# Gate and up projections of a four-FFN decoder kernel by seven block products for each pair of tiles

## The chip, the core and the metric

The kernel runs on one core of one Trainium2 chip. The metric is the device time of one execution in microseconds (us). PE is TensorE, PEld its weight loads, DVE is VectorE, ACT is ScalarE, POOL is GpSimd, SP is SyncE, which only issues transfers here.

## The reference

Two layers of a decoder over 520 token columns (512 of a prompt, 8 of single-token samples), all in float32. Each layer is: half an FFN, a mixer (mLSTM in layer 0, gated delta rule in layer 1), cross attention, half an FFN. So there are four FFNs, and each is this, with `D_MODEL` = 1024 and `D_FF` = 2816:

```python
def swiglu(h, w_gate, w_up, w_down):
    return (jax.nn.silu(h @ w_gate) * (h @ w_up)) @ w_down
...
        x = x + FFN_RES * swiglu(rms_norm(x, P['g_ffn1'][layer]), P['ffn1_w_gate'][layer],
                                 P['ffn1_w_up'][layer], P['ffn1_w_down'][layer])
```

## The kernel before

**Tiles.** Activations lie transposed in SBUF: 128 features on the partitions, 520 tokens along the free axis, so x is 8 chunks of 128x520. A float32 product is made from three matmuls of half-width floats: every operand is split into a high part (a rounding copy) and a low part (the rest), and high*high, high*low and low*high are added up in PSUM (lines 436 to 438 in `pe_unit`). A matmul has 128x128 weights and 260 token columns, so a weight tile of 1024x128, called a unit, is 8 chunks x 2 token halves x 3 = 48 matmuls.

**Phases.** The program is a list of phases, each with its units. An FFN is a gate-and-up phase of 44 units (gate and up in turn) and a down phase of 16 units of 66 matmuls. The gate-and-up phases are called FF10, FF20, FF11 and FF21 here, in the order in which they run. FF20 and FF21 follow the output projection of an attention (a phase of kind "out"), FF11 follows a down phase, FF10 follows the set-up. The loops run over groups of four units (`Fori` in `pe_phase`, `act_phase`, `dve_phase`, `sp_phase`).

**Work beside the matmuls.** Every engine takes its instructions in the order written, and semaphores order the engines among each other. For each unit SP issues the load of the weights to one of four buffers `raw` (`sp_phase`, line 503); ACT copies them to `w_hi` once the matmuls that used that buffer are done (`act_split`, line 525); DVE makes `w_lo` from the difference (`dve_split`, line 531). DVE takes the finished sums from PSUM and multiplies them by R, the root-mean-square factor of the tokens (lines 686 and 689); ACT makes the silu (line 598); DVE multiplies gate and up and splits the product to `hid_hi` and `hid_lo` (lines 692 to 694). POOL has nothing to do in these phases but a power for R at their start.

**Between the phases.** While a phase that updates x runs, ACT and DVE split each finished chunk of x (`act_chunk`, `dve_chunk`, lines 549 to 566), ACT squares it, and POOL adds the squares (`pool_chunks`, line 573). The next phase starts its first unit chunk by chunk as they come (`xg_ready`). Then TensorE sums the squares over the partitions (`pe_norm_tok`), DVE and POOL make the factor, and TensorE spreads it over the partitions (`pe_norm_bc`).

## Time and profile before

| | us |
|---|---|
| time, median of 3 runs | 2777.98 |
| lowest and highest run | 2776.93, 2783.21 |
| span of the profiled execution, first to last instruction | 2779.5 |

The four gate-and-up phases take 1027.6 us of the span. Read first how busy each engine is, then the chain that ended last, then each phase by itself: what TensorE does in it, and what the other engines still have to spare. Busy times of overlapping matmuls count once. A duration in a row is from the issue of an instruction to its end; where an engine's instructions follow without a gap, the next one starts a little before the last has ended.

### The profile page before, as it was taken

Reading aid. Unit: us, or ns where it says so; the run is one execution under the profiler, and the core shown is the slowest. Engines: PE = TensorE matmul, PEld = TensorE weight load, DVE = VectorE, ACT = ScalarE, POOL = GpSimd, SP = SyncE. Lnnn points to the kernel's source line nnn. Section 1 sums busy time; section 2 is a strip of 40 time slices with the busy share of each in tenths; the row PEclk is TensorE's granted clock in tenths of the full one; section 3 lists DMA queues with packets and bytes.
Section 4 is the critical chain, followed back from the end, with each engine's and each line's share of the span. In section 5 each row is a group of like instructions: output and inputs, shape, how many; then the busy total and the mean of one; then the engine's idle time right before and its main releaser. Section 6 shows DMA issues by size and latency. Waiting matters only on the chain.

```text
span 2779.5 us, 49878 instructions
## 1 busy us (share of the span) xinstructions
PE 2699.7 (97%) x21474; PEld 2591.4 (93%) x21474; DVE 1301.7 (47%) x2086; ACT 894.0 (32%) x1127; POOL 196.2 (7%) x171
## 2 busy tenths in 40 slices
PE   7999999999989999999999999999899989999999
PEld 7999999887876999999999999999797977999998
DVE  5444334335484444433444423678435673444422
ACT  4333222134233333322222222443424342333322
POOL 2000000011010100000000000001221000100000
PEclk9999999999999999999999999999999999999999
DMA  4333324222484233332233332223215582333331
GB/s 124 91 91 102 94 77 121 54 77 68 124 270 147 77 94 94 93 105 79 81 92 91 105 94 75 63 69 90 62 43 144 170 267 87 91 91 91 105 94 52
DMA packets 476867, 280.69 MB, mean 101 GB/s; under 512 B 24940, under 2 KB 465005, under 8 KB 476707
## 3 DMA queue, kind: packets, MB, share of 16 engines
q1 hardware_dynamic: 449720, 230.83, 29.4%
q0 software_dynamic: 8704, 33.56, 3.3%
q10 hardware_dynamic: 18314, 14.45, 1.6%
q8 instruction: 98, 1.61, 0.2%
q14 instruction: 31, 0.25, 0.0%
HBM read 261.31 MB, written 17.69 MB: 100 GB/s over the span
## 4 chain that ended last, share of the span: by engine, by line
PE 86%; DVE 6%; issue 3%; ACT 3%; DMA 1%; POOL 1%; ACTq 0%; SPq 0%; DVEq 0%; POOLq 0%
PE ACC L436 24%; PE ACC L437 24%; PE ACC L438 24%; PE ACC L1133 2%; PE M L2219 1%; DVE w_lo L531 1%; DMA raw<-in_xa_w_k 1%; ACT w_hi L525 1%; PE ACC L2219 1%; DVE cache L1234 1%; PE M L1487 1%; DVE w_lo L546 1%; PE M L2381 1%; PE M L1562 1%; PE M L1516 1%
## 5 line engine op out<-in xcount | busy, mean ns | idle before, releaser
L436 PE MATMUL ACC<-xg_hi,w_hi 128*128 128x260 f32 x3968 | 1130.2, 285 | 11.3 <-DVE w_lo L907 7.6
L437 PE MATMUL ACC<-xg_lo,w_hi 128*128 128x260 f32 x3968 | 1124.2, 283 | 0.0
L438 PE MATMUL ACC<-xg_hi,w_lo 128*128 128x260 f32 x3968 | 1123.6, 283 | 0.0
L531 DVE TENSOR_TENSOR w_lo<-raw,w_hi 128x1024 fp32r<-128x1024 f32 (+1 forms) x326 | 421.9, 1294 | 975.9 <-ACT w_hi L525 975.6
L436 PEld LDWEIGHTS ACC<-xg_hi,w_hi 128*128 128x128 f32 x3968 | 750.5, 189 | 13.1 <-issue 8.5
L437 PEld LDWEIGHTS ACC<-xg_lo,w_hi 128*128 128x128 f32 x3968 | 751.1, 189 | 0.0
L438 PEld LDWEIGHTS ACC<-xg_hi,w_lo 128*128 128x128 f32 x3968 | 751.1, 189 | 0.0
L525 ACT ACTIVATE w_hi<-raw 128x1024 fp32r<-128x1024 f32 (+1 forms) x326 | 363.4, 1115 | 1161.8 <-PE ACC L438 1143.6
L437 PE MATMUL ACC<-hid_lo,w_hi 128*128 128x260 f32 x1408 | 399.3, 284 | 0.0
L436 PE MATMUL ACC<-hid_hi,w_hi 128*128 128x260 f32 x1408 | 398.2, 283 | 0.0
L438 PE MATMUL ACC<-hid_hi,w_lo 128*128 128x260 f32 x1408 | 398.0, 283 | 0.0
L436 PEld LDWEIGHTS ACC<-hid_hi,w_hi 128*128 128x128 f32 x1408 | 265.3, 188 | 0.0
L438 PEld LDWEIGHTS ACC<-hid_hi,w_lo 128*128 128x128 f32 x1408 | 265.0, 188 | 0.0
L437 PEld LDWEIGHTS ACC<-hid_lo,w_hi 128*128 128x128 f32 x1408 | 264.6, 188 | 0.0
L573 POOL TENSOR_TENSOR ssq<-ssq,sq 128x520 f32<-128x520 f32 x56 | 77.4, 1383 | 1406.1 <-ACT sq L561 1395.2
L546 DVE TENSOR_TENSOR w_lo<-raw,w_hi 128x1024 fp32r<-128x1024 f32 (+1 forms) x48 | 62.0, 1291 | 115.3 <-ACT w_hi L543 115.2
L543 ACT ACTIVATE w_hi<-raw 128x1024 fp32r<-128x1024 f32 (+1 forms) x48 | 53.4, 1113 | 164.7 <-PE ACC L438 164.6
L598 ACT ACTIVATE tmp<-tmp 128x520 f32<-128x520 f32 x88 | 56.2, 639 | 145.2 <-DVE tmp L686 145.2
L436 PE MATMUL ACC<-memg_hi,w_hi 128*128 128x256 f32 x256 | 75.5, 295 | 12.2 <-DVE kT L721 8.5
L553 ACT ACTIVATE xg_hi<-x,cols 128x520 fp32r<-128x520 f32 x56 | 40.9, 731 | 115.0 <-DVE x L699 115.0
L565 DVE SCALAR_TENSOR_TENSOR xg_lo<-x,cols,xg_hi 128x520 fp32r<-128x520 f32 x64 | 54.0, 849 | 46.3 <-ACT xg_hi L553 44.7
L436 PE MATMUL ACC<-q_hi,w_hi 128*128 128x260 f32 x256 | 72.6, 284 | 1.1 <-DVE q_lo L1296 1.1
(556 smaller groups left out, 3262.1 us busy)
## 6 DMA issues: line engine op xcount, KB each, us to landing
raw<-in_ffn_w_gate SPq DMA_DIRECT2D x88, 512.0 KB, 3.8
raw<-in_ffn_w_up SPq DMA_DIRECT2D x88, 512.0 KB, 3.8
raw<-in_ffn_w_down SPq DMA_DIRECT2D x64, 704.0 KB, 4.6
cache<-in_cache_mem_k POOLq DMA_DIRECT2D x16, 1024.0 KB, 8.8
cache<-in_cache_mem_v POOLq DMA_DIRECT2D x16, 1024.0 KB, 8.2
raw<-in_gd_w_in SPq DMA_DIRECT2D x32, 512.0 KB, 4.2
raw<-in_ml_w_in SPq DMA_DIRECT2D x24, 512.0 KB, 3.9
raw<-in_xa_w_q SPq DMA_DIRECT2D x16, 512.0 KB, 4.4
```

The source lines that it names most:

```text
L436: pe.matmul(out, wh, hi[:, k0 + k, m], start=begin, stop=False)
L437: pe.matmul(out, wh, lo[:, k0 + k, m], start=False, stop=False)
L438: mm = pe.matmul(out, wl, hi[:, k0 + k, m], start=False, stop=end)
L525: act.activation(w_hi[:, j % 2, 0:n], raw[:, (j + d) % 4, 0:n], ACT.Copy).then_inc(w_hi_done, 1)
L531: dve.tensor_tensor(w_lo[:, j % 2, 0:n], raw[:, (j + d) % 4, 0:n], w_hi[:, j % 2, 0:n].bitcast(F32), ALU.subtract).then_inc(w_split, 1)
L543: eng.activation(w_hi[:, s, 0:n], raw[:, j - 2, 0:n], ACT.Copy).then_inc(w_hi_done, 1)
L546: eng.tensor_tensor(w_lo[:, s, 0:n], raw[:, j - 2, 0:n], w_hi[:, s, 0:n].bitcast(F32), ALU.subtract).then_inc(w_split, 1)
L565: dve.scalar_tensor_tensor(xg_lo[:, c, :], x[:, c, :], gcol(gain, c), xg_hi[:, c, :].bitcast(F32), ALU.mult, ALU.subtract).then_inc(xg_rea ...
L573: pool.tensor_tensor(ssq[:], ssq[:], sq[:, c % 2, :], ALU.add).then_inc(ssq_added, 1)
L598: act.activation(tmp[:, 1, 0:T], tmp[:, 0, 0:T], ACT.Silu).then_inc(silu_done, 1)
L1133: mm = pe.matmul(to, pd[:, m * XH + h, b * NS:(b + 1) * NS], cache[:, slot, m, c], start=False, stop=b == NS - 1 and m == MT - 1 and h % 2 ...
L2219: gd_pe.done(self.heads(g, lambda h, q: pe.matmul(out(g)[:, q], lhs(h), rhs(h), start=True, stop=True)), name, c, g)
```

## The change

In the gate-and-up phases the 1024x256 weights of two neighbouring tiles of the gate (or of the up) projection are a pair. Weights are cut to 2x2 blocks (two halves of the 1024 features, two tiles), tokens to two halves, and the 2x2 product is made with seven block products instead of eight, each 4 chunks x 3 matmuls of 260 columns. There are 22 pairs for each phase, even ones of the gate, odd ones of the up projection. The products are named 1 to 7. 1, 2 and 4 take blocks of the weights, 5, 6, 3 and 7 take sums of blocks (`total`, on POOL), and 5, 6, 7 and 4 take sums of token blocks (T1 to T4, made by DVE and ACT as x is finished). Products add up in PSUM in a fixed order, and partial sums are taken out in between by ACT (`keep_part`) and DVE (`c11`, `c12`, `c22`, `c21`). TensorE's order in a pair u is 1, 5, 2, then 4 of pair u-1, then 6, 3, 7; the last pair of a phase has 2 behind 7, and 4 of the last pair ends the phase. Weights are loaded 1 MB at a time to two buffers. Each of a pair's seven weight operands is split by ACT (`high`) and DVE (`low`) into a place of its own, 512 elements per partition; a place is free again when the product of the same name of the pair before is done (for 4: two pairs before). `hid` is kept in float32 and split to high and low part, 22 tiles of it, when the phase ends. ACT, DVE, POOL and SP run the 22 pairs written out, TensorE in a loop.

The diff, cut to its core:

```diff
-        def pool_chunks(pool, res):
+        def pool_chunks(pool, res, gu=None):
             for c in range(1, KC):
+                if gu is not None and c == (KC - 1 if res > 0 else 1):
+                    Q.pool_first(pool, gu)
                 pool.wait_ge(sq_done, KC * res + c + 1)
                 if c > 1:
                     pool.wait_ge(ssq_added, (KC - 1) * res + c - 1)
                 pool.tensor_tensor(ssq[:], ssq[:], sq[:, c % 2, :], ALU.add).then_inc(ssq_added, 1)
+            if gu is not None:
+                Q.pool_second(pool, gu)
             pool.wait_ge(nrm_ms, res + 1)
...
-                if ph.kind == "gateup" and j % 2 == 0:
-                    dve.tensor_tensor(halves(tmp[:, 0, 0:T]), acc_of(pair), halves(R[:]), ALU.mult).then_inc(acc_free, 1)
-                elif ph.kind == "gateup":
-                    n = i * 2 + j // 2
...
-                    own.link(dve.tensor_tensor(tmp[:, 2, 0:T], tmp[:, 1, 0:T], tmp[:, 2, 0:T], ALU.mult))
-                    own.link(dve.tensor_copy(hid_hi[:, bass.ds(n, 1), :].rearrange("p o t -> p (o t)"), tmp[:, 2, 0:T]))
-                    dve.tensor_tensor(hid_lo[:, bass.ds(n, 1), :].rearrange("p o t -> p (o t)"), tmp[:, 2, 0:T],
-                                      hid_hi[:, bass.ds(n, 1), :].rearrange("p o t -> p (o t)").bitcast(F32),
-                                      ALU.subtract).then_inc(hid_ready, 1)
-                elif ph.res is not None:
+                if ph.res is not None:
...
+        class Quads:
...
+            ORDER, FIRST, LAST = "1542637", "1526374", "1546372"
+            PE_ORDER = "1524637"
...
+            def bank(self, u, name):
+                a = (ACC[:, 0], ACC[:, 1], ACC[:, 2]) if u % 2 == 0 else (M[:, 2], ACC[:, 3], M[:, 3])
+                return a[{"2": 0, "1": 1, "6": 1, "7": 1, "4": 1, "5": 2, "3": 2}[name]][:, 0:TH]
...
+            def product(self, pe, u, name, x=None):
+                w, out = self.slot(u, name), self.bank(u, name)
+                for k in range(4):
+                    if x:
+                        x(k)
+                    hi, lo = self.operand(name, k)
+                    pe.matmul(out, w[:, 0, k], hi, start=k == 0 and name in "152", stop=False, skip_group_check=True)
+                    pe.matmul(out, w[:, 0, k], lo, start=False, stop=False, skip_group_check=True)
+                    mm = pe.matmul(out, w[:, 1, k], hi, start=False, stop=k == 3, skip_group_check=True)
+                mm.then_inc(q_mm, 1)
+            def pe_first(self, pe, ph):
...
+                pe.wait_ge(q_split, self.split(f, 0, "6"))
+                pe.wait_ge(q_snap, self.snapped(f, 0, 1))
+                self.product(pe, 0, "6", t(4))
+                pe_norm_tok(pe, r)
+                pe.wait_ge(q_split, self.split(f, 0, "3"))
+                pe.wait_ge(q_snap, self.snapped(f, 0, 2))
+                self.product(pe, 0, "3")
+                pe.wait_ge(q_split, self.split(f, 0, "7"))
+                pe.wait_ge(q_snap, self.snapped(f, 0, 3))
+                self.product(pe, 0, "7")
+                pe_norm_bc(pe, r)
...
+            def pe_pair(self, pe, f, u, i=None):
...
+                split("1")
+                if u >= 2:
+                    pe.wait_ge(q_post, n(self.post(f, u - 2, "21"), 8))
+                self.product(pe, u, "1")
+                split("5")
+                self.product(pe, u, "5")
+                if u < NP - 1:
+                    second()
+                pe.wait_ge(q_post, n(self.post(f, u - 1, "22"), 8))
+                self.product(pe, u - 1, "4")
+                split("6")
+                snapped(1)
+                self.product(pe, u, "6")
+                split("3")
+                snapped(2)
+                self.product(pe, u, "3")
+                split("7")
+                snapped(3)
+                self.product(pe, u, "7")
+                if u == NP - 1:
+                    second()
...
+            def high(self, act, ph, u, name):
+                f, prev = ph.ff, self.before(ph)
+                if name in self.SUM:
+                    act.wait_ge(q_sum, self.summed(f, u, name))
+                else:
+                    self.raw_wait(act, f, u)
+                if name == "4" and u >= 2:
+                    act.wait_ge(q_mm, self.made(f, u - 2, "4"))
+                elif name != "4" and u >= 1:
+                    act.wait_ge(q_mm, self.made(f, u - 1, name))
+                elif prev is not None and name in "15":
+                    act.wait_ge(w_split, prev.u0 + prev.units)
+                    act.wait_ge(mm_done, prev.u0 + prev.units - 1)
+                elif prev is not None:
+                    act.wait_ge(mm_done, prev.u0 + prev.units)
+                elif name == "4":
+                    su_pe.wait(act, "x", TB - 1)
+                act.activation(self.slot(u, name)[:, 0], self.source(u, name), ACT.Copy).then_inc(q_high, 1)
+            def low(self, dve, ph, u, name):
+                dve.wait_ge(q_high, self.split(ph.ff, u, name))
+                w = self.slot(u, name)
+                dve.tensor_tensor(w[:, 1], self.source(u, name), w[:, 0].bitcast(F32), ALU.subtract).then_inc(q_split, 1)
...
+            def act_chunk(self, act, ph, c, ready):
...
+                self.act_x(act, ph, c)
+                if last:
+                    self.high(act, gu, 0, "6")
...
+                elif last:
+                    for n in range(4, 8):
+                        self.act_t(act, f, n)
+                self.act_square(act, c, ph.res)
+                if last:
+                    for name in "374":
+                        self.high(act, gu, 0, name)
+            def dve_chunk(self, dve, ph, c):
...
+                for n in ([c - 4] if ph.kind == "out" else range(4 if last else 0)):
+                    if n == 0 or ph.kind == "out":
+                        dve.wait_ge(acc_free, ph.t0 + c + 1)
+                    self.dve_t23(dve, ph, f, n)
+                    if ph.kind == "out":
+                        self.dve_x(dve, ph, c)
+                    self.dve_t4(dve, ph, f, n)
+                    if last and n == (3 if ph.kind == "out" else 0):
+                        self.low(dve, gu, 0, "6")
+                    self.dve_t(dve, f, 4 + n)
...
+            def keep_part(self, act, f, u, n):
+                name = {1: "1", 2: "5", 3: "6"}[n]
+                act.wait_ge(q_mm, self.made(f, u, name))
+                if f > 0 or u > 0 or n > 1:
+                    act.wait_ge(t_ready, 8 * f + 8)
+                act.activation(snap[:, u % 2, n - 1], self.bank(u, name), ACT.Copy).then_inc(q_snap, 1)
...
+            def act(self, act, ph):
...
+                for u in range(NP - 1):
+                    if u > 0:
+                        self.high(act, ph, u, "7")
+                    self.keep_part(act, f, u, 1)
+                    self.high(act, ph, u + 1, "1")
+                    self.keep_part(act, f, u, 2)
+                    self.high(act, ph, u + 1, "5")
+                    if u % 2:
+                        self.silu(act, f, u - 1, 0)
+                    self.high(act, ph, u + 1, "4")
+                    self.high(act, ph, u + 1, "2")
+                    if u % 2:
+                        self.silu(act, f, u - 1, 1)
+                    self.keep_part(act, f, u, 3)
+                    self.high(act, ph, u + 1, "6")
+                    self.high(act, ph, u + 1, "3")
...
+            def c21(self, dve, f, u):
+                dve.wait_ge(q_mm, self.made(f, u, "4"))
+                dve.tensor_tensor(self.to(u, 1)[:, 0:TH], self.bank(u, "4"), self.scale(u, 1)[:, 0:TH], ALU.mult).then_inc(q_post, 1)
...
+            def full1(self, dve, f, u):
+                self.scaled_wait(dve, f, u, 0)
+                dve.wait_ge(q_post, self.post(f, u, "11" if u == NP - 1 else "12"))
+                y = self.to(u, 0)
+                dve.tensor_tensor(y, y, self.scale(u, 0), ALU.mult).then_inc(q_hid if u % 2 else q_gate, 1)
+            def dve(self, dve, own, ph):
...
+                for u in range(NP - 1):
+                    if u > 0:
+                        self.c22(dve, f, u - 1)
+                        self.low(dve, ph, u, "7")
+                        if u % 2:
+                            self.half2(dve, f, u - 1)
+                    self.low(dve, ph, u + 1, "1")
+                    self.low(dve, ph, u + 1, "5")
+                    if u == 0:
+                        dve.wait_ge(ssq_added, (KC - 1) * (r + 1))
+                    self.low(dve, ph, u + 1, "4")
+                    self.c11(dve, f, u)
+                    if u > 0:
+                        if u % 2 == 0:
+                            self.half2(dve, f, u - 1)
+                        self.c21(dve, f, u - 1)
+                    self.low(dve, ph, u + 1, "2")
+                    if u == 0:
+                        dve_mean(dve, r)
+                    self.low(dve, ph, u + 1, "6")
+                    self.c12(dve, f, u)
+                    self.low(dve, ph, u + 1, "3")
+                    if u == 0:
+                        dve_spread(dve, own, r)
+                    self.full1(dve, f, u)
...
+            def total(self, pool, f, u, name):
+                if name == "5":
+                    self.raw_wait(pool, f, u)
+                if u > 0:
+                    pool.wait_ge(q_split, self.split(f, u - 1, name))
+                if name in "63":
+                    pool.wait_ge(q_sum, self.summed(f, u, "5" if name == "6" else "6"))
+                q = lambda n: self.quarter(u, n)
+                a, b, op = {"5": (q("21"), q("22"), ALU.add), "6": (wS[:, 0], q("11"), ALU.subtract),
+                            "3": (wS[:, 1], q("12"), ALU.subtract), "7": (q("11"), q("21"), ALU.subtract)}[name]
+                pool.tensor_tensor(wS[:, self.SUM[name]], a, b, op).then_inc(q_sum, 1)
+            def pool_second(self, pool, ph):
...
+                self.total(pool, ph.ff, 0, "7")
+                self.total(pool, ph.ff, 1, "5")
...
+            def pool(self, pool, ph):
+                f = ph.ff
+                for u in range(NP):
+                    if u < NP - 1:
+                        for name in "637":
+                            self.total(pool, f, u + 1, name)
+                    if u % 2:
+                        self.ranged(pool, f, u - 1, 0)
+                    if u < NP - 2:
+                        self.total(pool, f, u + 2, "5")
+                    if u % 2:
+                        self.ranged(pool, f, u - 1, 1)
...
```

## Rows read from the trace of the kernel before

**Rows 1.** The page: busy us of the engines; chain that ended last, by engine.

```profile
PE 2699.7 (97%) x21474; PEld 2591.4 (93%) x21474; DVE 1301.7 (47%) x2086; ACT 894.0 (32%) x1127; POOL 196.2 (7%) x171
...
PE 86%; DVE 6%; issue 3%; ACT 3%; DMA 1%; POOL 1%; ACTq 0%; SPq 0%; DVEq 0%; POOLq 0%
```

**Rows 2.** Gate-and-up phases: busy us PE PEld DVE ACT POOL, clock, DMA share, GB/s.

```profile
948.30:1203.30 255.00, 254.59 (x2134) 254.18 (x2134) 121.41 (x155) 87.95 (x88) 2.78 (x3) 1.00 0.32 93
1330.40:1587.40 257.00, 256.61 (x2135) 256.20 (x2134) 121.37 (x155) 62.22 (x68) 2.53 (x2) 1.00 0.32 92
2381.50:2636.60 255.10, 254.69 (x2135) 254.28 (x2134) 121.41 (x155) 87.95 (x88) 2.86 (x3) 1.00 0.32 93
21.70:282.20 260.50, 259.05 (x2132) 258.66 (x2133) 128.44 (x160) 90.22 (x92) 8.41 (x6) 0.99 0.32 92
```

**Rows 3.** Timeline of TensorE: start us, duration us, instruction; 24 matmuls apart.

```profile
1000.06 0.28 PE L436 MATMUL ACC<-xg_hi,w_hi 128*128 128x260 f32 x1
...
1002.92 0.28 PE L436 MATMUL ACC<-xg_hi,w_hi 128*128 128x260 f32 x1
```

**Rows 4.** Groups by line and shape: busy us, mean ns, idle before, its cause.

```profile
L531 DVE TENSOR_TENSOR w_lo<-raw,w_hi 128x1024 fp32r<-128x1024 f32 x270 | 330.9, 1225 | 675.0 <-ACT w_hi L525 674.7
L525 ACT ACTIVATE w_hi<-raw 128x1024 fp32r<-128x1024 f32 x270 | 286.1, 1060 | 879.8 <-PE ACC L438 861.6 <-DMA raw<-in_xa_w_k 15.7 <-DVE tails L1874 2.3
...
L692 DVE TENSOR_TENSOR tmp<-tmp 128x520 f32<-128x520 f32 x88 | 61.6, 700 | 9.9
...
L598 ACT ACTIVATE tmp<-tmp 128x520 f32<-128x520 f32 x88 | 56.2, 639 | 145.2 <-DVE tmp L686 145.2
...
L553 ACT ACTIVATE xg_hi<-x,cols 128x520 fp32r<-128x520 f32 x56 | 40.9, 731 | 115.0 <-DVE x L699 115.0
```

**Rows 5.** Timeline of hand-overs: TensorE, ScalarE, VectorE; then VectorE to TensorE.

```profile
1330.43 0.28 PE L436 MATMUL ACC<-xg_hi,w_hi 128*128 128x260 f32 x1
...
1330.69 1.06 ACT L543 ACTIVATE w_hi<-raw 128x1024 fp32r<-128x1024 f32 x1 [6.89 <-PE ACC L438]
...
1331.79 1.23 DVE L546 TENSOR_TENSOR w_lo<-raw,w_hi 128x1024 fp32r<-128x1024 f32 x1 [6.72 <-ACT w_hi L543]
...
796.30 0.42 DVE L721 COPY kT<-ACC 128x256 f32<-128x256 f32 x1
...
796.83 0.19 PEld L436 LDWEIGHTS ACC<-memg_hi,w_hi 128*128 128x128 f32 x1 [2.89 <-DVE w_lo L531]
```

**Rows 6.** Timeline of VectorE and GpSimd in the set-up, both at work.

```profile
19.38 2.08 DVE L907 TENSOR_TENSOR w_lo<-raw,w_hi 128x1024 fp32r<-128x1024 f32 x1
...
21.39 1.79 DVE L565 SCALAR_TENSOR_TENSOR xg_lo<-x,cols,xg_hi 128x520 fp32r<-128x520 f32 x1
...
18.82 1.56 POOL L573 TENSOR_TENSOR ssq<-ssq,sq 128x520 f32<-128x520 f32 x1
...
20.57 2.05 POOL L573 TENSOR_TENSOR ssq<-ssq,sq 128x520 f32<-128x520 f32 x1 [0.19 <-ACT sq L898]
```

**Rows 7.** Timeline: GpSimd beside a VectorE instruction that reads PSUM, and GpSimd alone.

```profile
1985.31 1.16 POOL L2854 TENSOR_TENSOR rr<-NT,level 128x512 f32<-128x512 f32 x1
...
1985.10 0.69 DVE L2743 TENSOR_TENSOR XT<-XT,M 128x512 f32<-128x512 f32 x1 [2.05 <-PE M L2219]
...
1303.92 1.36 POOL L573 TENSOR_TENSOR ssq<-ssq,sq 128x520 f32<-128x520 f32 x1 [14.54 <-ACT sq L561]
```

**Rows 8.** Stretches around idle times of TensorE, columns as in rows 2.

```profile
21.00:25.00 4.00, 3.28 (x15) 3.31 (x16) 4.00 (x4) 3.15 (x7) 3.71 (x3) 0.50 0.44 131
25.00:30.00 5.00, 4.41 (x29) 4.20 (x28) 5.00 (x4) 3.49 (x5) 4.21 (x3) 0.79 0.00 0
...
794.00:798.00 4.00, 1.28 (x12) 1.17 (x11) 2.82 (x4) 2.11 (x2) 0.00 (x0) 1.00 0.77 216
```

**Rows 9.** The page, DMA issues: count, KB each, median us to landing.

```profile
raw<-in_ffn_w_gate SPq DMA_DIRECT2D x88, 512.0 KB, 3.8
...
raw<-in_ffn_w_down SPq DMA_DIRECT2D x64, 704.0 KB, 4.6
```

545 lines of the change are left out of this document (478 added, 67 removed).

## The prediction

> **What bounds the kernel now.** I read three views, in this order. The page first: TensorE is busy 97% of the span, VectorE 47%, ScalarE 32%, GpSimd 7%, and 86% of the chain that ended last is TensorE's own work [rows 1]. Then the four gate-and-up phases one by one: in 255 to 260 us TensorE is idle for 0.4 us (1.5 in the first), at a clock of 1.00, with VectorE busy for 121 us and GpSimd for 3 [rows 2]. Then the pace inside a phase: 24 matmuls take 2.86 us, so one takes 0.119 [rows 3]. 44 units of 48 matmuls at that pace make 251.7 us; the other 3.3 of FF20's 255.0 are the norm's small matmuls and their wait. So here a matmul left out is time won, for as long as the other engines can feed TensorE faster than now. The question is whether they can.
>
> **The change, part by part.**
>
> Matmuls. A pair has 7 x 12 = 84 matmuls instead of 96: 1.43 us for each product, 10.0 for a pair instead of 11.44. 22 pairs in four phases save 88 x 1.43 = 126 us. This is certain if nothing waits.
>
> Work of the others, per pair of 10.0 us. Durations of 1024 and 520 elements [rows 4] give, on the line through them, 0.69 us for VectorE on 512 elements, 0.63 for ScalarE on 512 and 0.42 on 260. VectorE's 256 columns from PSUM took 0.42 [rows 5]. ScalarE has 7 high parts, 3 saved sums and a silu for every second pair twice: 7 x 0.63 + 3 x 0.42 + 0.64 = 6.3 us. VectorE has 7 low parts, 4 sums from PSUM and two scalings: 7 x 0.69 + 4 x 0.42 + 0.43 + 0.70 = 7.6, less some 0.08 for each that follows another without a gap, 6.6. GpSimd has four sums of weight blocks, 1.16 each if they go like its 512-element row, and one scaling of 520 at 1.36 [rows 7]: 6.0. Each fits into 10.0. Weights: 512 KB land in 3.8 us and 704 in 4.6 [rows 9], so 1 MB in about 5.9 by the same line (an estimate), every 10.0 us. A buffer is free when the low part of product 2 is made, about 11 us before ScalarE first needs the next contents: hidden, with 5 us to spare.
>
> The port. In the set-up VectorE and GpSimd worked at once, each on two SBUF operands. A low part that takes 1.23 alone [rows 4] took 2.08; GpSimd's sum, 1.36 alone [rows 7], took 2.05 [rows 6]. They went in turns: the sum issued at 20.57 got going when the low part let go at 21.4 and ended at 22.62, and VectorE's next, issued at 21.39, ended at 23.18, that is 0.76 after about 22.4. So GpSimd keeps VectorE out for about 1.05 of its 1.36 us, and 0.9 for a sum of 512. VectorE's instruction with one operand in PSUM was not held up, 0.69 beside a GpSimd sum [rows 7]. Per pair GpSimd holds the port 4 x 0.9 + 1.05 = 4.65 us and VectorE's two-operand instructions 7 x 0.6 + 0.3 + 0.6 = 5.1: 9.75 of 10.0. That still fits, with VectorE late by a fraction of a pair.
>
> The steady pair, walked through. Count from the start of product 1 of an odd pair u. Hand-overs [rows 5]: TensorE to ScalarE 0.26, ScalarE to VectorE 0.04, VectorE to TensorE 0.11. Product 4 of u-1 stands fourth, so it runs from 4.30 to 5.73. ScalarE's next in line is the high part 4 of u+1, whose place that product frees: 5.99 to 6.63. VectorE is then still at the low part of 5 (its queue began with `c22` at 2.0, and three GpSimd turns held it up), so the low part of 4 goes 6.99 to 7.7, `c11` from 7.61, `c21` 7.96 to 8.40. ScalarE, with the high part of 2 done, waits for this `c21`, because the second silu of u-1 stands next in its queue: 8.43 to 9.08. Only then comes `keep_part` 3, which product 7 needs: 8.98 to 9.40. TensorE gets it at 9.55 instead of 8.60: a stall of **0.95 us**. In an even pair there is no silu: `keep_part` 3 follows product 6 directly, 7.42 to 7.84, against 8.60. There VectorE's `c22` of the pair before is done at 2.6 and product 4 wants it at 4.30. Nothing else comes near its limit. So every odd pair from 1 to 19 stalls: 10 x 0.95 = 9.5 us a phase. What standing fourth costs is in this: one place earlier the chain would begin 1.43 us earlier and the stall would be gone, with `c22` still in time by 0.3.
>
> The start of a phase after an "out" phase (FF20, FF21). Count from the end of the last old matmul. x is updated on VectorE by 0.95, the last chunk's high part on ScalarE by 1.72 [rows 4, 5]. Then come VectorE's token sums (about 0.45 each, done by 3.4), ScalarE's high part of them (780 elements, 0.86, by 4.3), the square (4.85), GpSimd's addition of it (held up by VectorE until 5.2, done at 6.5), GpSimd's sum for product 7, which the code puts behind that addition (until 8.05), the high parts of 7 and 4 (9.3), and only behind these in ScalarE's queue `keep_part` 1 (9.6). Product 6 waits for that and starts at 9.7 instead of 4.30: 5.4 us. Pair 1 loses about 0.8 more, its product 2 waiting for `c22` of pair 0, behind the spreading of R.
>
> FF11 follows a down phase. There the four token sums of the last chunk are made one after the other, VectorE, ScalarE, VectorE, 3.0 us each; the last is done at 14.4, and the same tail puts product 6 at 18.8: 14.5 us, and 0.8.
>
> FF10. The same queues from 14.9 us on, with GpSimd in turns with VectorE throughout, put product 6 of pair 0 at about 48 us, with three products done. From there 151 products at 1.44, the norm 2.4, the stalls 9.5 + 0.8 and the two items below (2.3 + 0.5) give 282 as the phase's end. Now it ends at 282.2 [rows 2].
>
> The clock. After 15 us without matmuls the granted clock was 0.50, and 0.79 on the mean of the next 5 us: about 5.4 us at 1.2 instead of 2.4 GHz, some 2.3 to 2.7 us lost; 2.7 us without matmuls left it at 1.00 [rows 8]. For the gap of 5.4 us I take 2.0 (bounds 0 and 2.7), for 14.5 us 2.3. The stalls of 0.95 are shorter than the harmless one.
>
> The end of a phase. 22 tiles of `hid` are split at 0.55 us each on ScalarE and 0.62 on VectorE, while the down phase uses one every 0.72. VectorE gets to tile 10 at 19.05, TensorE wants it at 18.6 (from product 1 of the last pair): 0.5 us. GpSimd's port is free by then.
>
> Sum. FF20: 154 x 1.432 = 220.6, norm 2.4, odd stalls 9.5, start 5.4 + 0.8 + 2.0, end 0.5: 241.2 for 255.0, so 13.8 less. FF21: 13.9 less. FF11, at its own pace 1% slower: 222.4 + 2.4 + 9.5 + 14.5 + 0.8 + 2.3 + 0.5 = 252.4 for 257.0, 4.6 less. FF10: about 0.5 less. Together 33 us off 2779.5, which makes 2746.5; the median lies 1.5 below that span: **2745 us**. Bounds of the unknown: if GpSimd's sums over strided blocks take 1.36 like the 520-element row, the odd stall grows to about 1.3 (14 us more); if the two engines don't disturb each other, it is 0.6 (14 us less); the clock, 8 us less or 2 more; FF10's start, 5 either way. That is 2720 to 2765 for this case.
>
> **A rule against it.** The rows show turns of about 1.05 us. The Trainium skill, page "SBUF — State Buffer", section "Who interferes with whom", says that a VectorE instruction with two SBUF inputs and a GpSimd instruction that reads SBUF exclude each other for the whole instruction. The trace agrees that they take turns, though GpSimd's turn was shorter than its duration. By the rule to the letter the port is full and the second rival below decides.
>
> **The rivals.**
>
> (a) The queues don't cross as I walked them, and TensorE runs through: no odd stall gives 38 us more, 2707; no late start either gives 2660. For it: every engine's sum is under 7.6 of 10.0. Against it: the order of ScalarE's queue is in the code, and each step in the chain to `keep_part` has a row.
>
> (b) VectorE becomes the bound, so the kernel gets **slower**. Place: VectorE's queue, which waits for GpSimd at five of its instructions in each pair. If it never finds the port free, a pair takes its 6.6 us and GpSimd's 4.65 on top, with little to overlap: about 11.4. Then a phase is 22 x 11.4 = 250.8 where the sum has 230.1, 20.7 more, and 83 in all: 2828. It turns from gain to loss when a pair takes 10.8 on the mean, since the 33 us are 0.37 for each of 88 pairs and my walk has 10.46. For it: 9.75 of 10.0 is nearly full. Against it: VectorE idles in my walk (2 us before the high part of 4), and GpSimd can use just that time.
>
> (c) Steady stalls and starts are both somewhat worse than walked, say 1.3 a stall and 8 us a start: 2765 to 2790, about no change.
>
> **How the numbers follow.** The forecast has 0.48, (a) 0.18, (b) 0.24, (c) 0.10. Not more than 0.2% apart, 5.6 us, is what a measurement can hardly tell from no change. (c) splits into 0.03 faster, 0.05 same, 0.02 slower. Faster 0.69, same 0.05, slower 0.26. Leaving out the far part of (a) and half of (b), the range is 2700 to 2805.
>
> **What would show it.** Right: TensorE's granted clock dips only at phase starts; the waits list `keep_part` before product 7 in odd pairs, ten times a phase, just under 1 us each; one long wait before product 6 of each phase, 5 to 15 us; GpSimd sums of 512 elements stretched from 1.16 to about 2. Wrong: waits of TensorE for low parts (`low`) inside steady pairs would be (b); no waits at product 7 would be (a); GpSimd sums far above 1.16 without VectorE beside them would move the whole sum.

## The result: slower by 1.4%

The changed kernel takes 2820.01 us (median of 4 runs, 2815.25 to 2824.65) beside 2780.6 for the kernel before (median of 4): a ratio of 1.0137, interval 1.0117 to 1.0157. The forecast was 2745, the range ended at 2805. The profiled run has a span of 2813.5 us, 34.0 more than the 2779.5 before.

The page of the changed kernel: its busy line, the granted clock in 40 slices, and the chain that ended last by engine.

```profile
PE 2616.4 (93%) x20418; PEld 2501.0 (89%) x20418; DVE 1846.6 (66%) x2798; ACT 1140.6 (41%) x1910; POOL 870.8 (31%) x611
...
PEclk7999999999999999999899999999999999899999
...
PE 59%; DVE 22%; issue 10%; ACT 4%; POOL 2%; DMA 1%; ACTq 0%; SPq 0%; POOLq 0%; DVEq 0%
```

Set beside [rows 1], TensorE has the 1056 matmuls less that were promised (21474 to 20418) and is busy for 83 us less; but its share of the last chain fell from 86% to 59%, and VectorE's rose from 6% to 22%. The time that was saved is idle time now. The four gate-and-up phases, in the order FF10, FF20, FF11, FF21, up to the first matmul on `hid` (columns as in [rows 2]; FF20 and FF21 are counted from the last matmul of the phase before, 3 us ahead of their first product, the other two from their first product):

```profile
20.19:295.69 275.50, 235.25 (x1868) 232.84 (x1869) 249.95 (x316) 139.82 (x267) 175.69 (x115) 0.94 0.28 87
955.50:1219.23 263.73, 238.81 (x1871) 236.20 (x1870) 239.12 (x298) 133.81 (x257) 173.09 (x113) 0.95 0.30 91
1346.17:1612.34 266.17, 235.11 (x1870) 232.73 (x1869) 242.83 (x307) 133.09 (x255) 167.22 (x109) 0.94 0.29 90
2406.00:2669.74 263.74, 238.83 (x1870) 236.15 (x1870) 238.99 (x298) 133.87 (x257) 172.94 (x113) 0.95 0.29 91
```

FF20 takes 263.7 us for the 255.0 of [rows 2], FF11 266.2 for 257.0, FF21 263.7 for 255.1, and FF10 ends 13.5 later than before. That makes 40.0; between FF10 and FF20 the kernel gains some 6 back, which leaves the 34. In all four VectorE is busy for no less time than TensorE (239 to 250 us, where [rows 2] had 121 to 128), and GpSimd for 167 to 176 where it had 3 to 8.

The largest of TensorE's waits in this kernel (us in total, times, longest):

```profile
PE ACC L1059 <- ACT snap L1350: 90.9, 38, 21.7
```

And two of them in FF20 on TensorE's timeline, each ahead of product 7 of an odd pair:

```profile
1038.23 0.39 PE L1059 MATMUL ACC<-T_hi,wq 128*128 128x260 f32 x1 [1.81 <-ACT snap L1350]
...
1083.45 0.39 PE L1059 MATMUL ACC<-T_hi,wq 128*128 128x260 f32 x1 [1.83 <-ACT snap L1350]
```

L1350 is `keep_part`. 36 of the 38 waits are steady ones, nine in each phase; the other two, the 21.7 us among them, stand before product 6 of FF10 and FF11. The stalls stand just where they were forecast, before product 7 in each odd pair. But from the last matmul of product 3 to the first of product 7 they cost 1.16 to 1.17 us in four of the steady odd pairs of FF20 (3 to 19) and 1.95 to 1.99 in five, not 0.95. Nine stalls lie at 1014.7, 1036.1, ... 1194.0, so two pairs take (1194.0 - 1014.7) / 8 = 22.41 us. Before they took 22.9, and the forecast was 21.0.

What stretched VectorE's instructions shows in the groups by line (busy us, mean ns, idle before):

```profile
L1158 DVE TENSOR_TENSOR wq<-wS,wq 128x512 fp32r<-128x512 f32 x352 | 491.0, 1395 | 53.0 <-ACT wq L1153 52.8
L1158 DVE TENSOR_TENSOR wq<-wraw,wq 128x512 fp32r<-128x512 f32 x264 | 245.3, 930 | 20.7 <-ACT wq L1153 20.4
L1530 POOL TENSOR_TENSOR wS<-wraw 128x512 f32<-128x512 f32 x176 | 275.9, 1569 | 107.2 <-DVE wq L1158 100.4 <-DMA wraw<-in_ffn_w_gate 5.3 <-PE ACC L479 1.5
```

And in one stretch of the timelines of GpSimd and VectorE in FF20:

```profile
1190.10 1.43 POOL L1530 TENSOR_TENSOR wS<-wraw 128x512 f32<-128x512 f32 x1 [0.63 <-DVE wq L1158]
1191.50 1.76 POOL L1550 TENSOR_TENSOR sq<-sq,R 128x520 f32<-128x520 f32 x1
...
1188.58 1.44 DVE L1158 TENSOR_TENSOR wq<-wS,wq 128x512 fp32r<-128x512 f32 x1
1189.95 0.42 DVE L1459 TENSOR_TENSOR sq<-sq,R 128x260 f32<-128x260 f32 x1
1190.29 1.79 DVE L1158 TENSOR_TENSOR wq<-wraw,wq 128x512 fp32r<-128x512 f32 x1
1192.01 1.80 DVE L1158 TENSOR_TENSOR wq<-wS,wq 128x512 fp32r<-128x512 f32 x1
1193.73 0.68 DVE L1158 TENSOR_TENSOR wq<-wraw,wq 128x512 fp32r<-128x512 f32 x1
```

A low part (L1158) takes 0.68 us when nothing is in its way, as the last row does. Beside a GpSimd sum (L1530) or scaling (L1550) it takes 1.8: begun at 1190.29, it ends at 1192.08, 0.55 after the sum's end at 1191.53. The idle time in brackets shows why they meet so regularly: a sum goes into the block that a low part has just been made from, so the end of a low part releases it. GpSimd had been idle for 0.63 us, and the sum begins 0.08 after that end (1188.58 + 1.44 = 1190.02, and 1190.10), while VectorE goes on with its next instructions. Of 352 sums 304 wait for a low part.

VectorE over eight times two pairs (1014.7 to 1194.0), and all waits of ScalarE from 990 to 1200 us:

```profile
1014.70:1194.00 179.30, 167.98 (x1346) 166.34 (x1345) 169.74 (x207) 89.84 (x176) 122.62 (x81) 0.97 0.30 94
...
ACT wq L1153 <- PE ACC L1061: 54.6, 46, 2.0
ACT snap L1350 <- PE ACC L1061: 25.1, 37, 1.9
ACT sq L1357 <- DVE sq L1443: 21.7, 10, 2.7
ACT snap L1350 <- PE M L1061: 4.9, 9, 0.5
```

VectorE is busy for 95% of the time. ScalarE waits for TensorE and, at the silu (L1357), for c21 (L1443), but never for a sum: GpSimd's own pace is not what holds the steady pairs up.

### The profile page after: what moved, and what is told of

Read it like the earlier page. It is cut to its first block, busy times and chain, and to the rows that moved or that the text cites. A ratio compares the mean times of both kernels' runs of the same rounds, so it can differ in the third digit from the quotient of the medians.

```text
span 2813.5 us, 50263 instructions
## 1 busy us (share of the span) xinstructions
PE 2616.4 (93%) x20418; PEld 2501.0 (89%) x20418; DVE 1846.6 (66%) x2798; ACT 1140.6 (41%) x1910; POOL 870.8 (31%) x611
## 4 chain that ended last, share of the span: by engine, by line
PE 59%; DVE 22%; issue 10%; ACT 4%; POOL 2%; DMA 1%; ACTq 0%; SPq 0%; POOLq 0%; DVEq 0%
PE ACC L477 11%; PE ACC L479 11%; PE ACC L478 11%; DVE wq L1158 10%; PE ACC L1059 4%; PE ACC L1061 4%; PE ACC L1060 4%; PE ACC L1764 2%; PE M L2850 1%; DVE w_lo L574 1%; ACT w_hi L568 1%; DMA raw<-in_xa_w_k 1%; PE ACC L2850 1%; POOL wS L1530 1%; DVE sq L1465 1%
## 5 line engine op out<-in xcount | busy, mean ns | idle before, releaser
L1158 DVE TENSOR_TENSOR wq<-wS,wq 128x512 fp32r<-128x512 f32 x352 | 491.0, 1395 | 53.0 <-ACT wq L1153 52.8
L574 DVE TENSOR_TENSOR w_lo<-raw,w_hi 128x1024 fp32r<-128x1024 f32 (+1 forms) x158 | 216.9, 1373 | 455.9 <-ACT w_hi L568 455.5
L1059 PE MATMUL ACC<-T_hi,wq 128*128 128x260 f32 x1232 | 360.5, 293 | 113.6 <-ACT snap L1350 90.9
L1061 PE MATMUL ACC<-T_hi,wq 128*128 128x260 f32 x1232 | 356.6, 289 | 0.0
L1060 PE MATMUL ACC<-T_lo,wq 128*128 128x260 f32 x1232 | 356.5, 289 | 0.0
L1059 PEld LDWEIGHTS ACC<-T_hi,wq 128*128 128x128 f32 x1232 | 240.3, 195 | 123.0 <-ACT snap L1350 61.9
L477 PE MATMUL ACC<-xg_hi,w_hi 128*128 128x260 f32 x1152 | 332.1, 288 | 4.4 <-DVE tmp L749 3.1
L478 PE MATMUL ACC<-xg_lo,w_hi 128*128 128x260 f32 x1152 | 327.1, 284 | 0.0
L479 PE MATMUL ACC<-xg_hi,w_lo 128*128 128x260 f32 x1152 | 327.0, 284 | 0.0
L1530 POOL TENSOR_TENSOR wS<-wS,wraw 128x512 f32<-128x512 f32 x176 | 260.8, 1482 | 159.5 <-DVE wq L1158 157.2
L1530 POOL TENSOR_TENSOR wS<-wraw 128x512 f32<-128x512 f32 x176 | 275.9, 1569 | 107.2 <-DVE wq L1158 100.4
L1158 DVE TENSOR_TENSOR wq<-wraw,wq 128x512 fp32r<-128x512 f32 x264 | 245.3, 930 | 20.7 <-ACT wq L1153 20.4
L1061 PEld LDWEIGHTS ACC<-T_hi,wq 128*128 128x128 f32 x1232 | 240.8, 195 | 0.0
```

Of the source, the lines that this page charges most:

```text
L477: pe.matmul(out, wh, xh, start=begin, stop=False)
L478: pe.matmul(out, wh, xl, start=False, stop=False)
L479: mm = pe.matmul(out, wl, xh, start=False, stop=end)
L574: dve.tensor_tensor(w_lo[:, j % 2, 0:n], raw[:, (j + d) % 4, 0:n], w_hi[:, j % 2, 0:n].bitcast(F32), ALU.subtract).then_inc(w_split, 1)
L1059: pe.matmul(out, w[:, 0, k], hi, start=k == 0 and name in "152", stop=False, skip_group_check=True)
L1060: pe.matmul(out, w[:, 0, k], lo, start=False, stop=False, skip_group_check=True)
```

## The experiments

Theory at the outset: the place of product 4 costs, through the chain c21, silu, `keep_part` 3, product 7. Rival (b) of the prediction: VectorE's queue is full, wherever the product stands. The ratios stand beside runs of the kernel before on the same chip, and are what is compared. "Two pairs" is the period of the steady stalls in FF20, or, where there are none, 168 matmuls at the mean pitch; "busy" is VectorE's busy time in it. The recorded expectations call the fourth place of product 4 "the move", and its third place the move undone.

| run | us | ratio to before, interval | two pairs, us | busy, us |
|---|---|---|---|---|
| the change | 2820.0 | 1.0137, 1.0117 to 1.0157 | 22.41 | 21.2 |
| e1_third | 2810.7 | 1.0126, 1.0101 to 1.0151 | 22.21 | 21.7 |
| e2_c21_early | 2829.1 | 1.0188, 1.0163 to 1.0214 | 22.75 | 22.5 |
| e3_small_sums | 2747.7 | 0.9891, 0.9868 to 0.9914 | 20.70 | 14.4 |
| e4_fill | 2812.1 | 1.0131, 1.0104 to 1.0158 | 22.25 | 21.8 |
| e5_vsums | 2758.2 | 0.9924, 0.9907 to 0.9940 | 20.70 | 19.3 |
| e6_vsums_third | 2757.4 | 0.9912, 0.9895 to 0.9928 | 20.70 | 19.6 |
| e8_vsums_third_start | 2757.0 | 0.9908, 0.9892 to 0.9925 | 20.70 | 19.6 |
| e10_start | 2814.6 | 1.0122, 1.0106 to 1.0139 | 22.46 | 21.5 |
| e9_vsums_c21 | 2737.4 | 0.9842, 0.9825 to 0.9858 | 20.17 | 19.3 |
| e11_best | 2733.7 | 0.9826, 0.9807 to 0.9846 | 20.17 | 19.3 |
| e12_half | 2792.0 | 1.0043, 1.0026 to 1.0060 | 21.76 | 18.5 |
| e15_third_free | 2733.9 | 0.9816, 0.9793 to 0.9838 | 20.16 | 19.4 |

**Product 4 third instead of fourth** (e1_third).

```diff
-    PE_ORDER = "1524637"
+    PE_ORDER = "1542637"
...
-                if u < NP - 1:
-                    second()
                 pe.wait_ge(q_post, n(self.post(f, u - 1, "22"), 8))
                 self.product(pe, u - 1, "4")
+                if u < NP - 1:
+                    second()
```

> Undoes the move alone: the last product of the pair before stands third among the next pair's, as its seven products are otherwise. Theory A (the place of the move is what costs): in an odd pair VectorE's c21 waits for that product, and silu, keep_part 3 and product 7 wait behind c21; one place earlier the chain begins 1.43 us earlier, so the 5 stalls of 1.17 us and 5 of 1.95 to 1.99 us in a phase fall to 0 and 0.5 us, and the stretches at half clock behind them go too. FF20 would take 263.7 - 14 - 8 = about 242 us, its steady odd pairs at most 0.6 us late; the whole kernel 2820 - 4 x 20 = about 2740 us (2725 to 2755). Theory B (VectorE and GpSimd in turns at the SBUF port bound the pair, wherever the product stands): the idle time goes to another product of the pair, FF20 stays at 260 to 265 us and the kernel at 2808 to 2825 us.

**Product 4 fourth, c21 ahead of low part 4 in odd pairs** (e2_c21_early).

```diff
-                    self.low(dve, ph, u + 1, "4")
+                    if u % 2 == 0:
+                        self.low(dve, ph, u + 1, "4")
                     self.c11(dve, f, u)
...
                         self.c21(dve, f, u - 1)
+                    if u % 2:
+                        self.low(dve, ph, u + 1, "4")
                     self.low(dve, ph, u + 1, "2")
```

> The move stays; in odd pairs VectorE does c11 and c21 before low part 4 of the next pair, not after it. Theory A (order in VectorE's queue behind the fourth place): c21 no longer stands behind a low part of 0.9 to 1.8 us, so the stall before product 7 falls from 1.17 and 1.97 us to at most 0.6 us, unless the fourth place itself, which ends at 5.73 us, then holds c21; 5 x 1.0 + 5 x 1.6 = 13 us a phase and most of the 8 us at half clock go: about 2820 - 4 x 17 = 2750 us (2735 to 2770). Theory B (turns at the port bound the pair): what low part 4 no longer delays there comes back at low part 2 or 6 and the kernel stays at 2808 to 2825 us.

Theory A falls in both. With the product third the ratio is that of the change within its error, and a stall of 1.5 us stays in each second pair; with c21 early it is half a per cent worse. One of the stalls of e1_third, 1.53 us from the last matmul of product 3, and a steady stretch of 8 x 2 pairs (columns as in [rows 2]):

```profile
1016.07 0.39 PE L1059 MATMUL ACC<-T_hi,wq 128*128 128x260 f32 x1 [1.37 <-ACT snap L1350]
...
1014.40:1192.10 177.70, 166.12 (x1347) 162.52 (x1345) 173.94 (x209) 91.60 (x176) 124.15 (x81) 1.00 0.30 95
```

And with c21 early, with one group of its low parts:

```profile
1020.50:1202.50 182.00, 168.84 (x1347) 166.62 (x1345) 180.32 (x209) 89.80 (x176) 122.86 (x81) 0.97 0.29 93
...
L1158 DVE TENSOR_TENSOR wq<-wraw,wq 128x512 fp32r<-128x512 f32 x264 | 306.6, 1174 | 7.6 <-ACT wq L1153 7.4
```

VectorE is busy for 173.9 of 177.7 us (98%) and 180.3 of 182.0 (99%). The chain was shortened, and the queue that it runs through turned out to be full. With c21 early the low parts from `wraw` are held up more: they took 1174 ns on the mean instead of 930, while those from `wS` hardly changed (1356 and 1395). Why this order makes them meet more of GpSimd's work was not followed.

**Sums of a quarter of the size** (e3_small_sums).

```diff
+                kk = slice(0, 4 if u == 0 else 1)
-                q = lambda n: self.quarter(u, n)
+                q = lambda n: self.quarter(u, n)[:, kk]
...
-                pool.tensor_tensor(wS[:, self.SUM[name]], a, b, op).then_inc(q_sum, 1)
+                pool.tensor_tensor(wS[:, self.SUM[name], kk], a, b, op).then_inc(q_sum, 1)
```

> Leaves out three quarters of GpSimd's sums of weight blocks from the second pair of each phase on: each sum is made for the first of the four row chunks only (128 elements a partition, not 512). Everything else is as in the changed kernel, the fourth place too. Theory A' (the stalls are longer than the forecast 0.95 us because sums hold VectorE's low parts up longer than I took): the low parts from wS fall from 1395 ns towards their time alone, 700 ns, the chain to c21 is 1.5 us or more shorter, the steady stalls are under 0.4 us and the halved stretches behind them gone: 2820 - 4 x 17 = about 2750 us (2735 to 2765). Theory C (the order alone sets the stall, the port does not): low parts get faster but the stalls of 1.17 us or more remain: 2800 to 2820 us.

```profile
L1158 DVE TENSOR_TENSOR wq<-wS,wq 128x512 fp32r<-128x512 f32 x352 | 274.0, 778 | 114.0 <-ACT wq L1153 113.2
...
998.80:1164.40 165.60, 163.51 (x1347) 161.88 (x1345) 114.86 (x209) 89.79 (x177) 60.47 (x80) 1.00 0.32 102
```

A' holds: the low parts from `wS` fall from 1395 to 778 ns, the stalls to 0.42, and the kernel is 2.4% faster than the change, at the fourth place and with every other instruction and wait unchanged. Two pairs take 20.70 us, where the runs further below that have no stall take 20.17: what GpSimd's sums do to VectorE is the whole of the steady loss but 0.5 us in two pairs.

**TensorE kept busy in part of the stall** (e4_fill).

```diff
+                if u % 2 and 1 < u < NP - 1:
+                    for _ in range(8):
+                        pe.matmul(M[:, 0, 0:TH], xg_hi[:, 0, 0:P], xg_hi[:, 0, 0:TH], start=True, stop=True, skip_group_check=True)
                 split("7")
                 snapped(3)
```

> Adds eight matmuls that nobody reads (8 x 0.119 = 0.95 us) before the wait of product 7 in the odd pairs 3 to 19, so that TensorE idles 0.2 and 1.0 us there instead of 1.17 and 1.97; the wait itself is unchanged. Theory D (the idle time of nearly 2 us is what lets the clock fall to half for the 3.2 to 3.4 us behind it): these stretches go, 4 or 5 a phase of 1.65 us each, 7 to 8 us; without them VectorE does not catch up, so the stalls are all of the longer kind, 5 x 0.8 = 4 us more; net 3 to 5 us a phase, 2800 to 2808 us. Rival E (the clock falls with or without idle time there): the stretches at half pitch stay and the kernel takes 2815 to 2825 us.

In the changed kernel some stalls were followed by matmuls at half pitch. Two short stretches of its trace, around the stall at 1036 and just behind it, and then the steady stretch of e4_fill:

```profile
1036.60:1039.10 2.50, 0.87 (x6) 0.88 (x7) 2.04 (x4) 1.84 (x4) 2.23 (x2) 0.93 0.00 0
1038.90:1042.30 3.40, 3.40 (x18) 3.40 (x18) 3.40 (x4) 0.95 (x2) 2.14 (x3) 0.52 0.86 257
```

```profile
1017.50:1195.50 178.00, 171.03 (x1411) 169.38 (x1410) 174.36 (x209) 89.79 (x176) 124.47 (x81) 1.00 0.30 95
```

The clock stays at 1.00 with the fillers, so D is right about its cause, and two pairs take 22.25 instead of 22.41. But D's gain of 12 to 20 us did not come: by the ratio the kernel gains nothing that can be told from none (1.0131 and 1.0137). So the half clock ran in time that TensorE would have spent waiting for VectorE.

**The sums made on VectorE itself** (e5_vsums), first with product 4 at the fourth place, then **at the third** (e6_vsums_third). The diff is cut; sums 3 and 7 and the second scaling move in the same way.

```diff
-                for u in range(NP):
-                    if u < NP - 1:
-                        for name in "637":
-                            self.total(pool, f, u + 1, name)
...
+                for name in "637":
+                    self.total(pool, f, 1, name)
...
                     self.low(dve, ph, u + 1, "2")
+                    if u < NP - 2:
...
+                        self.total(dve, f, u + 2, "5")
                     self.low(dve, ph, u + 1, "6")
                     self.c12(dve, f, u)
+                    if u % 2:
+                        self.ranged(dve, f, u - 1, 0)
+                    if u < NP - 2:
+                        self.total(dve, f, u + 2, "6")
```

> The fourth place stays. GpSimd's four sums of weight blocks (from pair 2 on) and its scaling of silu's result (up to pair 18) are done by VectorE, in its own queue, so GpSimd is idle in the steady pairs. Theory B' (VectorE's queue bounds the pair because a GpSimd sum takes more of VectorE's time, by holding its instructions up, than the sum would take on VectorE): the undo of the move takes 22.23 us for two pairs with VectorE busy for 98% of it, of which its own instructions make 2 x 6.6 = 13.2 us and the hold-ups by 10 GpSimd instructions 8.6, 0.86 each. Done on VectorE, 8 sums at 0.60 and 2 scalings at 0.61 make 6.0: 19.2 us, under TensorE's 20.0. Two pairs then take 20.0 to 20.8 us instead of 22.4, low parts take 0.7 us, and the kernel about 2820 - 38 x 2.0 = 2744 us (2725 to 2765), faster than the kernel before. Rival F (VectorE was bound by its own work or by latencies and GpSimd's help was worth having): 6 us more on VectorE make two pairs 25 us or more, and the kernel 2900 us or more.

> As the run with the sums on VectorE, and the pair's last product third among the next pair's. If VectorE is no longer the bound, the place decides now: the walk without hold-ups by GpSimd gave a stall of 0.6 us in each odd pair for the fourth place and none for the third, so this run is 10 x 0.6 x 4 = 24 us faster than the run with the sums on VectorE alone, about 2720 us. If VectorE's queue still bounds the pair, or the walk through it is wrong, both take the same time within 8 us.

Giving VectorE ten more instructions in two pairs takes 2.1% off the kernel and makes it faster than the one before. The groups of e5_vsums:

```profile
L1158 DVE TENSOR_TENSOR wq<-wS,wq 128x512 fp32r<-128x512 f32 x352 | 246.8, 701 | 26.4 <-ACT wq L1153 26.2
L1158 DVE TENSOR_TENSOR wq<-wraw,wq 128x512 fp32r<-128x512 f32 x264 | 183.6, 696 | 51.3 <-ACT wq L1153 51.1
L1544 DVE TENSOR_TENSOR wS<-wS,wraw 128x512 f32<-128x512 f32 x160 | 109.6, 685 | 0.0
```

And its steady stretch:

```profile
1000.60:1166.20 165.60, 163.51 (x1346) 161.87 (x1345) 154.54 (x289) 89.85 (x177) 0.00 (x0) 1.00 0.32 102
```

VectorE is busy for 154.5 / 8 = 19.3 us in two pairs. 8 sums at 0.60 and 2 scalings at 0.61 (their distances in the queue) are 6.0 of it, which leaves 13.3 for its own work; the prediction had 2 x 6.6 = 13.2. In the changed kernel it was busy for 169.7 / 8 = 21.2, so ten GpSimd instructions held it up for 7.9 us, 0.79 each, and 0.84 each in e1_third. In a queue as full as this one, an instruction on GpSimd costs VectorE more (0.8) than a sum made there (0.60).

The third place is no better than the fourth here (0.9912 and 0.9924). At the fourth, 0.42 us are lost before product 7 as `keep_part` 3 is late; at the third, 0.44 before product 4, which waits for c22 behind VectorE's new sum 3. So the expectation of 24 us for the place fell.

**The order in VectorE's queue, with GpSimd out of the way**: c21 ahead of low part 4 at the fourth place (e9_vsums_c21); sum 3 behind c22 at the third (e15_third_free). The edit of e9_vsums_c21 to e5_vsums is that of e2_c21_early; this is the edit of e15_third_free, beside e6_vsums_third:

```diff
                     if u > 0:
+                        self.total(dve, f, u + 1, "3")
                         self.total(dve, f, u + 1, "7")
...
-                    if u < NP - 2:
-                        self.total(dve, f, u + 2, "3")
```

> The run with the sums on VectorE (20.70 us for two pairs, 0.42 us of stall before product 7 in odd pairs), with c21 ahead of low part 4 in odd pairs besides. There VectorE is busy for 93% of the time, so order should decide now: c21 comes 0.6 us earlier, the stall of 0.42 us goes, two pairs take 20.3 us, and the kernel 38 x 0.4 = 15 us less than with the sums alone: about 2743 us (2737 to 2750). Rival: VectorE's queue is the bound all the same (19.3 of 20.3 us is as good as full), and the stall moves to another product: within 5 us of the run with the sums alone, about 2758 us.

> What the moved place is worth once VectorE has time to spare: the sums on VectorE, the pair's last product third (the move undone), and VectorE's sum 3 behind c22 of the pair before, which in the run with the third place held product 4 up by 0.44 us. To be set beside the run with the sums on VectorE, the fourth place and c21 ahead of low part 4, which had no stall in a steady pair (two pairs 20.1 us, 2737 us). If the place itself is worth nothing and only what stands behind it in VectorE's queue counts: no stall in a steady pair here either, two pairs 20.1 us, 2732 to 2743 us. If one place is better by itself: a stall of 0.3 us or more remains in each second pair, 2745 us or more.

Both remove the last steady stall. 180 us of e9_vsums_c21:

```profile
990.00:1170.00 180.00, 180.00 (x1501) 180.00 (x1500) 171.81 (x322) 100.46 (x197) 0.00 (x0) 1.00 0.33 103
```

And of e15_third_free:

```profile
990.00:1170.00 180.00, 180.00 (x1503) 180.00 (x1502) 173.11 (x322) 104.53 (x197) 0.00 (x0) 1.00 0.32 100
```

TensorE has no idle time left at either place, with VectorE busy for 95 and 96%. The intervals overlap (0.9825 to 0.9858, 0.9793 to 0.9838). The edit that made e2_c21_early slower is worth 0.8% here: order counts once the queue has room, and not before.

**Half of the sums on VectorE** (e12_half).

```diff
                     self.low(dve, ph, u + 1, "1")
+                    if u > 0:
+                        self.total(dve, f, u + 1, "3")
...
                     self.full1(dve, f, u)
+                    if u < NP - 2:
+                        self.total(dve, f, u + 2, "6")
...
-                        for name in "637":
+                        for name in "637" if u == 0 else "7":
+                            if u > 0:
+                                pool.wait_ge(q_sum, self.summed(f, u + 1, "3"))
                             self.total(pool, f, u + 1, name)
```

> The changed kernel with two of the four sums (6 and 3) on VectorE, the other two and the scaling still on GpSimd. It measures the price of one sum in either place. By the theory of hold-ups a GpSimd instruction costs VectorE's queue 0.86 us and a sum made there 0.60: for two pairs 13.2 + 4 x 0.60 + 6 x 0.86 = 20.8 us and the idle time of some 0.4, 21.2 us, half way between 22.4 and 20.7 or a little better; the kernel 2770 to 2790 us. Rival (it is a handing over between the two engines, not the number of sums, that costs; it remains here, since each sum still waits for the other engine): 22 us or more for two pairs, 2810 us or more.

2792 us lies between the two theories, and neither describes it: VectorE is busy for only 18.5 of 21.76 us. By the reckoning above six GpSimd instructions cost it 18.5 - 13.3 - 4 x 0.60 = 2.8 us here, 0.47 each, so the 0.8 is no fixed price. Its queue has room, and a stall of 1.49 us before product 7 stays. Eight times two pairs, and VectorE, GpSimd and TensorE around one stall:

```profile
1007.10:1181.20 174.10, 163.49 (x1347) 161.85 (x1345) 148.03 (x241) 89.84 (x176) 72.89 (x49) 1.00 0.31 97
...
1114.02 1.76 DVE L1158 TENSOR_TENSOR wq<-wraw,wq 128x512 fp32r<-128x512 f32 x1 [1.22 <-ACT wq L1153]
1115.71 0.42 DVE L1429 TENSOR_TENSOR hid<-M,snap 128x260 f32<-128x260 f32 x1
1116.05 0.41 DVE L1443 TENSOR_TENSOR sq<-ACC,R 128x260 f32<-128x260 f32 x1
...
1113.93 1.31 POOL L1554 TENSOR_TENSOR sq<-sq,R 128x520 f32<-128x520 f32 x1
...
1117.46 0.39 PE L1059 MATMUL ACC<-T_hi,wq 128*128 128x260 f32 x1 [1.33 <-ACT snap L1350]
```

This is the chain of the prediction by itself. VectorE idles until the high part of 4 comes, begins the low part of 4 at 1114.02, and a GpSimd scaling begun 0.09 before takes the port: 1.76 instead of 0.68. c21 (L1443) follows 1.08 later than it could, and the stall is 0.42 + 1.07 = 1.49, with 0.42 from e5_vsums, where nothing holds the low part up. So there are two limits near each other: a chain that one hold-up of 1.1 us lengthens, and a queue that ten of them fill.

**The start of a phase reordered**: on the changed kernel (e10_start), on e6_vsums_third (e8_vsums_third_start), and on e9_vsums_c21, there with the hand-over of the sums in the first pairs moved too (e11_best, whose diff has more than this core).

```diff
                 if last:
+                    self.keep_part(act, f, 0, 1)
                     for name in "374":
                         self.high(act, gu, 0, name)
...
-                if gu is not None and c == (KC - 1 if res > 0 else 1):
+                if gu is not None and c == (1 if res == 0 else KC - 2 if Q.before(gu).kind == "out" else KC - 1):
```

> The changed kernel with the reordering of the first pair of a phase alone (ScalarE saves product 1 straight after the last square; after an out phase GpSimd's first sums ahead of an addition of squares and VectorE's low part 5 behind the update of x); sums on GpSimd and the fourth place as they are. If the start is a loss of its own: 18 us less, 2802 us. Rival (VectorE's and GpSimd's queues are behind from the first pair on, so that what the start gives back is waited for in pairs 1 to 3): 2812 to 2820 us.

> As the run before it, with the first pair of a phase reordered besides: ScalarE saves product 1 of pair 0 straight after the last square instead of behind three high parts; after an out phase GpSimd's first sums stand ahead of an addition of squares, and VectorE's low part 5 stands behind the update of x. Expected if the late start was the queues that the trace shows (before product 6 a wait of 4.98 us, before product 5 one of 2.1): some 4 us less in each of FF20, FF21 and FF11 and 6 in FF10, 18 us together: about 2702 us. Rival: the tail of pair 0 waits for GpSimd's and VectorE's work in any order, and it takes what the run before it takes, within 6 us.

> As the run before it, with the reordered first pair of a phase, and GpSimd's sums 6, 3 and 7 of pair 1 ahead of its power for the norm, and VectorE's first sums (of pair 2) behind the spreading of R. In the run that had the first of these alone, what the start gave back (product 6 earlier) was lost at 970.4 us, 5.2 us, because VectorE's first sum waited for GpSimd's sum 7 of pair 1. Without that wait the start is 5 us shorter in each of four phases, so 20 us less than the run before it: about 2723 us (2715 to 2735), 2% under the kernel before. Rival: the chain from the last x update to the low parts of pair 0 sets the start in any order: within 6 us of the run before it.

The rivals hold in all three: each ratio is within the error of its partner's (1.0122 and 1.0137; 0.9908 and 0.9912; 0.9826 and 0.9842). e11_best's 2733.7 us lies in its forecast range, but it is 4 us and not 20 below its partner. The time without products changed places and nearly kept its sum. In the changed kernel's FF20 the gaps between products are 3.18, 2.11, 4.98, 1.50, 0.92 and 2.32 up to product 7 of pair 1, 15.0 us (1.50 and 0.92 are the norm's small matmuls); in e10_start they come to 14.9. From the last matmul before FF20 to that product 7 the two kernels take 37.7 and 36.8 us. What bounds the first pair is open; these three reorderings do not shorten it beyond the error.

## Why the prediction was wrong, point by point

- **Matmuls saved, 126 us; work of ScalarE and of VectorE by itself; weights hidden.** Right. 1056 matmuls are gone, VectorE's own work is 13.3 us in two pairs for 13.2 forecast, and the weights landed in 5.3 us for the estimate of 5.9.
- **The port: "That still fits, with VectorE late by a fraction of a pair."** This is the step that failed. The duration of a turn was about right: 4.65 us a pair, and 4.0 to 4.2 measured. But the sum set GpSimd's 4.65 beside VectorE's two-operand work, 5.1, and compared 9.75 with 10.0, as if only the port could be full. VectorE works its instructions off in order; while one is held, the reads of PSUM queued behind it wait too. e12_half shows it in its rows: `c11` and `c21`, which read PSUM, follow the held low part 1.08 late. VectorE's whole 6.6 belonged in the sum: 6.6 + 4.65 = 11.25 against 10.0. Measured: 21.2 us busy and 1.2 idle in two pairs, 11.2 each.
- **Rival (b).** It said just this, 11.4 a pair (its terms add up to 11.25), the turning point at 10.8, and 2828 us; the result is 11.2 and 2820. It got 0.24 on the ground that GpSimd "can use just that time" in which VectorE idles. The trace shows the opposite: the end of a low part releases a sum, so it starts when VectorE goes on. The sign that was named for (b), waits of TensorE for low parts in steady pairs, did not come; the sign named for the forecast did. From 1000 to 1200 us TensorE waits for nothing but `keep_part`, nine times: VectorE's full queue reaches TensorE by way of c21, the silu and `keep_part` 3. So what TensorE waits for did not tell which of the two was true; VectorE's busy time did, 21.2 us for two pairs whose products take TensorE 20.0. The rule that stood against the change, in the Trainium skill, page "SBUF — State Buffer", section "Who interferes with whom", pointed to (b): the two instructions exclude each other for the whole of one of them. It was set aside because a turn in [rows 6] was shorter than the instruction. The trace of the changed kernel agrees with the rule in its consequence, and nearly in its letter: the low part above ends 0.55 us after the sum does, little less than the 0.68 it takes by itself.
- **The steady stall, 0.95 before product 7 in odd pairs.** The place and the chain were right, and e12_half shows the chain by itself. The size was not: 1.17 and 1.97, 22.41 us for two pairs where 21.0 were forecast. 9.5 to 10 times 1.4 us is 14 us a phase, the whole miss of FF10 (13.5 later than before, where 0.5 earlier was forecast) and of FF11 (266.2 for 252.4).
- **"One place earlier the chain would begin 1.43 earlier and the stall would be gone."** Wrong, as e1_third shows: a stall of 1.5 us stays, and VectorE is busy for 98%. The fourth place costs nothing that these runs can tell from none, in any of the three couples: e1_third and the change, e6_vsums_third and e5_vsums, e15_third_free and e9_vsums_c21 (these two each with its own order in VectorE's queue). What costs is that GpSimd makes the sums.
- **The starts.** FF11's gap before product 6 is 14.86 us for 14.5 forecast, and FF10's product 6 starts at 48.7 for 48. FF20 and FF21 were mis-sized: there are two waits ahead of the one forecast.

```profile
958.66 0.36 PE L1059 MATMUL ACC<-xg_hi,wq 128*128 128x260 f32 x1 [3.02 <-issue]
962.29 0.39 PE L1059 MATMUL ACC<-T_hi,wq 128*128 128x260 f32 x1 [1.95 <-DVE x L741]
971.44 0.56 PE L1059 MATMUL ACC<-T_hi,wq 128*128 128x260 f32 x1 [4.68 <-issue]
```

 These rows of the changed kernel's FF20 are products 1, 5 and 6 of pair 0. The gaps are 3.18, 2.11 and 4.98, together 10.3 where the walk had 5.4: it took products 1, 5 and 2 as running through from the last old matmul (4.30) and had a wait for product 6 alone. These 4.9 us are the larger part of the 8.7 by which FF20 and FF21 miss more than FF11 (22.5 and 13.8); the rest was not told apart.
- **The clock.** The stalls of 0.95 were taken as harmless. None came out so short, but those next to it kept the clock at 1.00: 1.0 us in e4_fill, 1.5 in e1_third. Those of nearly 2 us did bring the half clock about every second time. In steady pairs it cost next to nothing (e4_fill).
- **Open:** between FF10's end and FF20's start the changed kernel runs some 6 us faster than before, over the same matmuls. Almost half of it is one stretch of the mixer: matmuls that take from 601 to 607 us at a granted clock of 0.50 before run from 612.7 to 616.0 at 1.00 in the changed kernel. No run shows that the change brings this about.
